# Half of the conv layer's gate units moved ahead of the GLU units, three vector blocks moved behind, and the rows of ln_b and final_g made among the last attention units

## The chip, the cores and the metric

The kernel runs on the 8 cores of one Trainium2 chip, each with its own copy of the program and its own tokens; the cores don't exchange data. The metric is the device time of the slowest core in microseconds, the median over several runs.

## The reference

One inference step of a trunk of two layers on 128 context tokens and 256 latent tokens with 2048 channels. Layer 0 is a mixer of windowed grouped-query attention and neighbourhood attention, layer 1 a convolution module. Ahead of each stands an RMSNorm with a modulation by a conditioning vector. Cut to what matters here:

```python
def modulation(cond, w, b):                      # w: 2048 x 6144, one per layer
    m = (jax.nn.silu(cond) @ w + b)[:, None, :]
    return jnp.split(m, 3, axis=-1)              # shift, scale, gate

def conv_mixer(h, w_in, dw, dw_b, ln_g, ln_b, w_out):
    a, g, z = jnp.split(h @ w_in, 3, axis=-1)    # w_in: 2048 x 6144
    u = a * jax.nn.sigmoid(g)                    # GLU
    u = depthwise_conv(u, dw, width=31) + dw_b
    y = jax.nn.silu(layer_norm(u, ln_g, ln_b)) * jax.nn.silu(z)
    return y @ w_out                             # w_out: 2048 x 2048

for layer in range(DEPTH):                       # DEPTH = 2
    shift, scale, gate = modulation(c, ada_w[layer], ada_b[layer])
    h = rms_norm(x, norm_g[layer]) * (1 + scale) + shift
    out = attn_mixer(h, ...) if layer % 2 == 0 else conv_mixer(h, ...)
    x = x + gate * out
y = rms_norm(x, final_g)
```

All is in float32.

## The kernel before

**The stream.** Every core reads all weights. They come in loads of one megabyte ([128, 2048] float32) into a ring of eight buffers, w_raw. The string PLAN is the order of the 228 loads: "m" are 32 blocks of the modulation matrix of layer 0, "a" are 64 blocks of the other modulation matrices (16 each for gate 0, scale 1, shift 1, gate 1; a48 to a63 are those of gate 1), "w" are the 132 units of the weight matrices. "Place n" below is the n-th letter of PLAN, from 0. SP (SyncE) issues the loads in this order. For a load at place i it waits until PE has used the load at place i - 8. feed(n) in SP's program issues everything up to the unit n, vector blocks ahead of it included. Between two feeds SP waits for other things and issues small DMAs; while it waits there, nothing of the stream is issued.

**Units.** A unit holds 512 rows (four contraction tiles of 128) of a chunk of 512 columns; four units make a chunk. The chunks are, in order, k and v of attention (units 0 to 19), its gate z (20 to 35), q (36 to 51), the output projection O (52 to 67), GLU (68 to 99, pairs of a and g), the conv gate CZ (100 to 115), and the last projection P (116 to 131). O and P go by contraction rows first: their last four units, 64 to 67 in O, complete one column chunk each.

Most units are *split*: ACT copies half of a unit to w_hi in float32r (line 775), DVE subtracts it from the raw data to give w_lo (line 1043), and PE makes three float32r products out of high and low parts (lines 508 to 510). *Direct* halves go to PE as float32 without a split: the second half of each GLU unit (line 498) and all of CZ and P. The latter two use only 64 tokens, and two products run side by side in two column halves of the array (line 491). feed(n) in the programs of ACT and DVE makes their parts of all units below n, each as its data lands, and skips direct halves without a wait.

**Vector blocks.** A block "m" or "a" is four products of the conditioning vector with 128 rows of a modulation matrix into vec_acc (line 440). PE does all blocks that stand in PLAN ahead of a unit before that unit (vectors_to).

**The handover from layer 0 to layer 1.** After each of the units 64 to 67 DVE adds gate times the result to x (update, x_done 1 to 4), and ACT sums the squares of the new x (line 937). After x_done 4: root, reciprocal, a diagonal matrix of 1/rms; PE multiplies x by it (four fills of a PSUM bank, "x1"), DVE makes h1 from each with gain and shift (h1_full), ACT makes h_hi and DVE h_lo from h1 (h1_ready). Before the x1 fills PE does all vector blocks ahead of unit 68, then copies the rows ln_b and final_g to all partitions (repeat_row, line 536), which ACT stores from the bank (line 876). Three PSUM banks ("side") serve all such fills in the order of SIDE_USES. In SP's program stands here:

```python
            feed(U_GLU)
            sp.wait_ge(x_done, 4)
            # two 4 KB rows of dw_b
            feed(U_GLU + 5)
            sp.wait_ge(side_ready, USE["x1", 3] + 1)
            # x moved within SBUF, 256 KB
            feed(W_UNITS)
```

and in DVE's, for each group g of four tiles: modulate (line 1264), wait for h_hi, h_lo (line 1269), and for g = 0 and 1 feed(U_GLU + g + 1).

**The conv layer.** Each pair of GLU chunks gives u (tanh on ACT, product on DVE). PE turns it ("u"), DVE does the depthwise convolution tile by tile (lines 1295 and 1297), PE turns the result back ("c"), then mean ("mu"), variance ("var"), normalisation, swish times gate, and a turn to y2T ("y2"), which P multiplies. LATE says ahead of which unit, counted from U_GLU, PE does each of these. The gate of the layer comes from the last vector ("gate1").

Of the kernel before, what the change touches and what calls it, by code (L numbers as in the profile page):

```python
# [62 lines left out]
PLAN = "m" * 10 + ("ww" + "m" * 8) * 2 + "ww" + "m" * 6 + "ww" + "aaaa" + "wa" * 12 + "w" * 12 + "wwa" * 4 + "www"  # L63
PLAN += "wawaa" * 9 + "waw" + "wwwww" + "a" * 7 + "wwwa" * 9 + "w" * 37
# [44 lines left out]
SIDE_USES += [("shift1", 0)] + [("ln_b", j) for j in range(2)] + [("fin_g", j) for j in range(2)] + [("x1", g) for g in range(4)]  # L109
# [14 lines left out]
def hybrid_trunk(nc, x_seq, cache_k, cache_v, smalls, mods, ada_w, ada_b, weights, rpb_rows,  # L124
                 ln_g, ln_b, dw_b, final_g, y_out, k_new, v_new):
    ctx = ExitStack()
    with ctx:
# [181 lines left out]
        def acc_use(c, t=0):  # L309

            if c >= C_P:
                return C_Z + C_CZ + 2 + c - C_P
            if c >= C_CZ:
                return C_Z + C_CZ + (c - C_CZ) // 2
# [16 lines left out]
        def _(sp):  # L331
# [62 lines left out]
            feed(U_GLU)  # L394
# [4 lines left out]
            feed(U_GLU + 5)  # L399
# [11 lines left out]
        def _(pe):  # L411
# [35 lines left out]
            def unit(u, between=None):  # L447
# [4 lines left out]
                if C_O <= c < C_GLU or c >= C_P or c < 2:  # L452
                    base = U_O if C_O <= c < C_GLU else U_P if c >= C_P else 0
# [8 lines left out]
                for half in range(2):
# [7 lines left out]
                    for i in range(HALF_KT):  # L470
# [24 lines left out]
                        for t in range(sets):  # L495
# [1011 lines left out]
```

## Time and profile before

| | us |
|---|---|
| median of 3 runs | 751.08 |
| the three runs | 750.9, 752.98, 751.08 |
| the profiled execution | 754.16 |
| span of its slowest core, 3 | 752.4 |
| spans of all cores | 745.5 to 752.4 |
| busy PE, DVE, ACT on core 3 | 642.4, 360.7, 272.6 |

The span runs from the first to the last instruction of a core. The profiled execution is one run; its time is 1.8 us more than its span. The DMA line of the page is the busy share of the core's 16 DMA engines, in 40 slices of the span.

### The profile page before, as it was taken

What the parts mean: (1) busy time and instruction counts of PE and PEld (TensorE: products, weight loads), DVE (VectorE), ACT (ScalarE), POOL (GpSimd) and SP (SyncE); (2) the same over time, 40 slices, a digit from 0 to 9 for tenths busy, and PEclk for the clock granted to TensorE, in tenths of its full rate; (3) what the DMA queues carried; (4) which work ended last, traced back from release to release, by engine and by line L of the source; (5) the groups of instructions that cost most, each with busy time, mean ns of one, the idle gap of its engine ahead of it and who ended that gap; (6) DMA issues with size and microseconds to landing.
All of it is one profiled execution on the core that took longest, in us unless ns stands there. A gap on an engine that the chain in (4) does not pass through costs nothing.

```text
span 752.4 us, 8386 instructions; the slowest of 8 cores (745.5 to 752.4 us)
## 1 busy us (share of the span) xinstructions
PE 642.4 (85%) x3234; PEld 397.8 (53%) x3234; DVE 360.7 (48%) x518; ACT 272.6 (36%) x415; POOL 14.5 (2%) x24
## 2 busy tenths in 40 slices
PE   2888787699999997878889999977799998898865
PEld 0454435376676784555555565634355554465433
DVE  1031422434233785576455454752627887984102
ACT  3450302344342864544535434532432323212101
POOL 0001101100000000000000000000000000000001
PEclk9999587799999999989988999997899999999999
DMA  9999999999999999999999999999799999999995
GB/s 268 340 335 334 338 338 339 336 334 339 330 337 338 325 316 337 336 332 335 326 336 311 328 333 345 334 338 341 261 319 335 338 337 342 333 338 338 337 335 190
DMA packets 34785, 246.07 MB, mean 327 GB/s; under 512 B 3949, under 2 KB 3981, under 8 KB 5303
## 3 DMA queue, kind: packets, MB, share of 16 engines
q1 hardware_dynamic: 34410, 244.95, 97.4%
q8 instruction: 26, 0.43, 0.2%
q10 hardware_dynamic: 336, 0.59, 0.2%
q14 instruction: 13, 0.11, 0.1%
HBM read 244.41 MB, written 0.85 MB: 326 GB/s over the span
## 4 chain that ended last, share of the span: by engine, by line
PE 47%; DMA 34%; DVE 11%; ACT 3%; DVEq 2%; ACTq 2%; issue 1%; SPq 0%
DMA w_raw<-in_weights 25%; PE acc L508 9%; PE acc L510 8%; PE acc L509 8%; PE vec_acc L440 6%; DMA w_raw<-in_mods 5%; DVE work L1295 4%; DVE conv_t L1297 3%; PE acc L498 3%; DVE w_lo L1043 3%; PE acc L491 2%; DMA w_raw<-in_ada_w 2%; DMA params_and_consts<-in_smalls 2%; PE side L558 2%; ACT w_hi L775 2%; ACTq L891 2%
## 5 line engine op out<-in xcount | busy, mean ns | idle before, releaser
L1043 DVE TENSOR_TENSOR w_lo<-w_raw,w_hi 128x1024 fp32r<-128x1024 f32 x168 | 198.7, 1225 | 126.1 <-ACT w_hi L775 122.6
L775 ACT ACTIVATE w_hi<-w_raw 128x1024 fp32r<-128x1024 f32 x168 | 169.7, 1052 | 204.5 <-DMA w_raw<-in_weights 193.5
L440 PE MATMUL vec_acc<-w_raw,cond_cols 128*32 128x512 f32 x768 | 101.3, 628 | 14.9 <-DMA w_raw<-in_mods 7.2
L508 PE MATMUL acc<-w_hi,h_hi 128*128 128x512 f32 x192 | 87.8, 457 | 22.5 <-DVE w_lo L1043 21.1
L508 PE MATMUL acc<-w_hi,seq_hi 128*128 128x512 f32 x160 | 67.8, 424 | 15.5 <-DVE w_lo L1043 15.5
L510 PE MATMUL acc<-w_hi,h_lo 128*128 128x512 f32 x192 | 77.8, 405 | 0.0
L509 PE MATMUL acc<-w_lo,h_hi 128*128 128x512 f32 x192 | 77.7, 405 | 0.0
L508 PEld LDWEIGHTS acc<-w_hi,h_hi 128*128 128x128 f32 x192 | 37.4, 195 | 59.9 <-DVE w_lo L1043 30.0
L509 PE MATMUL acc<-w_lo,seq_hi 128*128 128x512 f32 x160 | 65.7, 411 | 0.0
L510 PE MATMUL acc<-w_hi,seq_lo 128*128 128x512 f32 x160 | 65.5, 409 | 0.0
L498 PE MATMUL acc<-w_raw,h 128*128 128x512 f32 x128 | 61.8, 606 | 0.0
L508 PEld LDWEIGHTS acc<-w_hi,seq_hi 128*128 128x128 f32 x160 | 31.8, 198 | 37.1 <-DVE w_lo L1043 23.3
L440 PEld LDWEIGHTS vec_acc<-w_raw,cond_cols 128*32 128x32 f32 x768 | 18.3, 110 | 61.7 <-issue 35.1
L491 PE MATMUL acc<-w_raw,y_t 128*64 128x256 f32 x256 | 31.2, 385 | 13.8 <-DMA w_raw<-in_weights 11.7
L509 PEld LDWEIGHTS acc<-w_lo,h_hi 128*128 128x128 f32 x192 | 37.7, 196 | 8.8 <-issue 2.9
L510 PEld LDWEIGHTS acc<-w_hi,h_lo 128*128 128x128 f32 x192 | 37.6, 196 | 8.8
L1295 DVE TENSOR_TENSOR work<-u_t,params_and_consts 128x1984 f32<-128x1984 f32 x16 | 35.6, 2225 | 7.0 <-ACTq L959 5.8
L1061 DVE COPY vector_rows<-vec_acc 128x512 f32<-128x512 f32 x6 | 4.1, 690 | 69.6 <-PE vec_acc L440 69.4
L1297 DVE TENSOR_REDUCE conv_t<-work 128x64 f32<-128x1984 f32 x16 | 35.5, 2220 | 1.2
L510 PEld LDWEIGHTS acc<-w_hi,seq_lo 128*128 128x128 f32 x160 | 31.6, 198 | 7.8
L509 PEld LDWEIGHTS acc<-w_lo,seq_hi 128*128 128x128 f32 x160 | 31.8, 199 | 7.0
L498 PEld LDWEIGHTS acc<-w_raw,h 128*128 128x128 f32 x128 | 24.7, 193 | 18.7 <-issue 15.9
(174 smaller groups left out, 622.3 us busy)
## 6 DMA issues: line engine op xcount, KB each, us to landing
w_raw<-in_weights SPq DMA_DIRECT2D x131, 1024.0 KB, 15.0
w_raw<-in_ada_w SPq DMA_DIRECT2D x64, 1024.0 KB, 14.1
w_raw<-in_mods SPq DMA_DIRECT2D x32, 1024.0 KB, 21.9
x_seq<-in_x_seq SPq DMA_DIRECT2D x2, 1024.0 KB, 8.3
params_and_consts<-in_smalls SPq DMA_DIRECT2D x1, 1208.0 KB, 13.1
w_raw<-in_weights SPq DMA_DIRECT2D x4, 256.0 KB, 20.8
cache_k_rows<-in_cache_k SPq DMA_DIRECT2D x1, 640.0 KB, 15.3
v<-in_cache_v SPq DMA_DIRECT2D x1, 640.0 KB, 15.6
```

Of the source, the lines that this page charges most:

```text
L440: end = pe.matmul(vec_acc[REP * j:REP * (j + 1)], cs_cols[:, t], raw[:, i % RAW, j * N:(j + 1) * N], start=(b == start), stop=(b == vector ...
L491: end = pe.matmul(acc_of(c)[0][rows, col:col + N // 2], tokens, half_of(raw, W_LOADS[u], n)[:, piece], start=(kt == 0), stop=(kt == KT - 1))
L498: end = pe.matmul(out, h1[:, kt], half_of(raw, W_LOADS[u], n)[:, cols], start=(kt == 0), stop=(kt == KT - 1))
L508: pe.matmul(out, xh, wh, start=(kt == 0), stop=False)
L509: pe.matmul(out, xh, wl, start=False, stop=False)
L510: end = pe.matmul(out, xl, wh, start=False, stop=(kt == KT - 1))
L558: end = pe.matmul(bank[:, t * P:(t + 1) * P], rows[:, f * P:(f + 1) * P], diag[:, t], start=True, stop=True)
L775: act.activation(w_hi[:, hi_slot(n)], half_of(raw, i, n), ACT.Copy).then_inc(hi_ready, 1)
L891: act.drain().then_inc(pt_ready, 1)
L1043: dve.tensor_tensor(half_of(w_lo, i, n), half_of(raw, i, n), w_hi[:, hi_slot(n)].bitcast(F32), ALU.subtract).then_inc(lo_ready, 1)
L1295: dve.tensor_tensor(products, moved, taps.unsqueeze(1).broadcast_to([P, OUT, TAPS]), ALU.mult)
L1297: dve.tensor_reduce(convT[:, f], products, mybir.AxisListType.X, ALU.add)
```

## The change

The 16 units of the conv gate CZ are cut in two: eight (CZA, units 68 to 75, which give the first 1024 columns of the order in which they are packed) stand ahead of GLU (now 76 to 107), eight (CZB, 108 to 115) behind it. CZA needs h1 only. PLAN has a new order of the vector blocks: some of scale 1 and gate 0 come earlier, four in place of seven (a48 to a51) stand ahead of the first unit of the conv layer, and the last three stand between the units 112 and 115. PE leaves the last two blocks that stand ahead of unit 68 until after the x1 fills. The rows of ln_b and final_g are made ahead of the units 62 to 65. DVE makes two groups of h1 ahead of the first h_lo. The tanh of the first gate chunk pair moves from behind the GLU pairs to ahead of them. LATE is adapted.

```diff
-PLAN = "m" * 10 + ("ww" + "m" * 8) * 2 + "ww" + "m" * 6 + "ww" + "aaaa" + "wa" * 12 + "w" * 12 + "wwa" * 4 + "www"
-PLAN += "wawaa" * 9 + "waw" + "wwwww" + "a" * 7 + "wwwa" * 9 + "w" * 37
+PLAN = "m" * 10 + ("ww" + "m" * 8) * 2 + "ww" + "m" * 6 + "ww" + "aaaa" + "wawawaa" * 4 + "w" * 12 + "wwa" * 4 + "www"
+PLAN += "wawa" * 4 + "wawaa" * 5 + "waw" + "wwwww" + "aaaa" + "w" * 8 + "wwwwa" * 8 + "wwwwa" + "wawawa" + "w" * 17
...
+ROWS_AT = {U_O + 10: ("ln_b", 0), U_O + 11: ("ln_b", 1), U_O + 12: ("fin_g", 0), U_O + 13: ("fin_g", 1)}
...
-LATE = [(10, "u", 0), (18, "u", 1), (21, "c", 0), (26, "u", 2), (29, "c", 1), (33, "u", 3), (37, "c", 2), (41, "c", 3)]
-LATE += [(42, "mu", 0), (44, "var", 0), (47, "y2", 0), (50, "gate1", 0), (51, "gate1", 1), (53, "y2", 1)]
+LATE = [(10, "u", 0), (18, "u", 1), (21, "c", 0), (26, "u", 2), (29, "c", 1), (33, "u", 3), (35, "c", 2), (38, "c", 3)]
+LATE += [(38, "mu", 0), (39, "var", 0), (40, "y2", 0), (43, "gate1", 0), (44, "gate1", 1), (46, "y2", 1)]
...
@@ direct
-            return u >= U_CZ or u >= U_GLU and n % 2 == 1
+            return u >= U_CZB or U_CZA <= u < U_GLU or u >= U_GLU and n % 2 == 1
...
@@ SP
-            feed(U_GLU)
+            feed(U_CZA)
             sp.wait_ge(x_done, 4)
...
-            feed(U_GLU + 5)
+            feed(U_CZA + 5)
             sp.wait_ge(side_ready, USE["x1", 3] + 1)
...
@@ PE
+                        elif c == C_CZA:
+                            pe.wait_ge(h1_full, kt // 4 + 1)
...
-            for u in range(FIRST_HEAD + HEADS + 2, U_GLU):
+            for u in range(FIRST_HEAD + HEADS + 2, U_CZA):
+                if u in ROWS_AT:
+                    name, j = ROWS_AT[u]
+                    if j == 0:
+                        pe.wait_ge(lnb_in if name == "ln_b" else fg_in, 16)
+                    repeat_row(name, 1, j, 0 if name == "ln_b" else REP)
                 if u == SHIFT1_AT:
                     columns("shift1", 0, V_SHIFT1, pick_of[:])
                 unit(u)
-            vectors_to(U_GLU)
-
-            pe.wait_ge(lnb_in, 16)
-            for j in range(2):
-                repeat_row("ln_b", 1, j)
-            pe.wait_ge(fg_in, 16)
-            for j in range(2):
-                repeat_row("fin_g", 1, j, REP)
-
+
+            vectors(blocks_before(U_CZA) - 2)
             pe.wait_ge(diag_ready, 4)
...
@@ ACT
+            act.wait_ge(v_sent, 16)
+            for u, (name, j) in ROWS_AT.items():
+                feed(u)
+                store_rows(name, j, lnb if name == "ln_b" else fing)
+            act.drain().then_inc(fing_ready, 1)
             for j in range(4):
-                feed(min(U_O + 14 + j, U_GLU))
+                feed(min(U_O + 14 + j, U_CZA))
                 act.wait_ge(x_done, j + 1)
...
             root(1, small[:, 13:14])

-            act.wait_ge(v_sent, 16)
-            for j in range(2):
-                store_rows("ln_b", j, lnb)
-            for j in range(2):
-                store_rows("fin_g", j, fing)
-            act.drain().then_inc(fing_ready, 1)
...
+            tanh_of(C_CZA + 1, 4)
...
-            tanh_of(C_CZ + 1, 8)
...
@@ DVE
-            for g in range(4):
+            def modulate(g):
+
                 bank = wait_side(dve, "x1", g)
...
+            def low_h1(g):
+
                 dve.wait_ge(h1h_ready, g + 1)
...
+            modulate(0)
+            modulate(1)
+            for g in range(4):
+                low_h1(g)
                 if g < 2:
                     feed(U_GLU + g + 1)
+                    modulate(g + 2)
+
+            silu_gate(C_CZA + 1, 4, z_gate[:, 0:N])
...
-                    feed(u0 + (4, 5, 7, 9)[i])
+                    feed(min(u0 + (4, 5, 7, 9)[i], U_CZB + 2))
                     conv_tile(4 * j + i)
-            silu_gate(C_CZ + 1, 8, z_gate[:, 0:N])
```

The rest adapts chunk numbers, PSUM uses, semaphore counts and the packing of the weights on the host.

## Rows read from the trace of the kernel before

**Rows 1.** The page: header, DMA busy tenths in 40 slices, GB/s.
```profile
span 752.4 us, 8386 instructions; the slowest of 8 cores (745.5 to 752.4 us)
PE 642.4 (85%) x3234; PEld 397.8 (53%) x3234; DVE 360.7 (48%) x518; ACT 272.6 (36%) x415; POOL 14.5 (2%) x24
...
DMA  9999999999999999999999999999799999999995
GB/s 268 340 335 334 338 338 339 336 334 339 330 337 338 325 316 337 336 332 335 326 336 311 328 333 345 334 338 341 261 319 335 338 337 342 333 338 338 337 335 190
```

**Rows 2.** Busy time by window: engines, then granted clock, DMA share, GB/s.
```profile
497.00:503.00 6.00, 4.96 (x16) 3.51 (x20) 3.75 (x5) 1.40 (x3) 0.00 (x0) 0.72 1.00 336
...
540.00:550.00 10.00, 10.00 (x33) 4.75 (x32) 2.45 (x2) 2.47 (x3) 0.00 (x0) 0.88 0.59 182
```

**Rows 3.** Waits of the SP queue: total, times, longest us.
```profile
SPq L401 <- PE side L685: 15.5, 1, 15.5
SPq L398 <- DVEq L1248: 8.4, 1, 8.4
```

**Rows 4.** Timeline of the SP queue: start, us from first to last issue.
```profile
504.88 1.54 SPq L361 DMA_DIRECT2D w_raw<-in_weights  x3
...
528.60 14.33 SPq L361 DMA_DIRECT2D w_raw<-in_weights  x3
```

**Rows 5.** Timeline 455 to 484 us: a row, its copy, a split unit.
```profile
463.84 1.07 PE L536 MATMUL side<-ln_rows,ones 1*64 1x512 f32 x4
464.96 0.60 ACT L876 ACTIVATE ln_g<-side 128x512 f32<-128x512 f32 x1 [3.12 <-PE side L536]
...
474.92 2.00 ACT L775 ACTIVATE w_hi<-w_raw 128x1024 fp32r<-128x1024 f32 x2 [2.06 <-DMA w_raw<-in_weights]
475.63 0.16 PEld L440 LDWEIGHTS vec_acc<-w_raw,cond_cols 128*32 128x32 f32 x8 [0.35 <-issue]
...
477.30 0.50 PE L508 MATMUL acc<-w_hi,y_hi 128*128 128x512 f32 x1 [0.60 <-DVE w_lo L1043]
```

**Rows 6.** Timeline 484 to 513 us: units 66 and 67, update, last vector blocks.
```profile
490.12 1.99 ACT L775 ACTIVATE w_hi<-w_raw 128x1024 fp32r<-128x1024 f32 x2
...
492.47 0.50 PE L508 MATMUL acc<-w_hi,y_hi 128*128 128x512 f32 x1 [2.18 <-DVE w_lo L1043]
...
495.09 0.39 PE L510 MATMUL acc<-w_hi,y_lo 128*128 128x512 f32 x1
...
495.69 1.99 ACT L775 ACTIVATE w_hi<-w_raw 128x1024 fp32r<-128x1024 f32 x2
...
503.46 0.69 DVE L1247 TENSOR_TENSOR residual<-residual,tmp 128x512 f32<-128x512 f32 x1
...
508.77 1.07 PE L440 MATMUL vec_acc<-w_raw,cond_cols 128*32 128x512 f32 x8 [1.71 <-DMA w_raw<-in_ada_w]
...
512.24 1.93 PE L440 MATMUL vec_acc<-w_raw,cond_cols 128*32 128x512 f32 x8 [2.40 <-DMA w_raw<-in_ada_w]
```

**Rows 7.** w_raw's loads, 480 to 560 us: core 3, then core 7.
```profile
DMA to landing us min/median/max: 7.0/13.2/24.6
...
DMA to landing us min/median/max: 5.5/12.9/25.8
```

**Rows 8.** Timeline: DVE's modulate of one group; one direct unit.
```profile
529.24 1.36 DVE L1264 TENSOR_SCALAR h<-side,gain,shift 128x128 f32<-128x128 f32 x4
...
701.72 1.95 PE L491 MATMUL acc<-w_raw,y_t 128*64 128x256 f32 x16 [1.65 <-issue]
```

**Rows 9.** Chain that ended last: attend of two heads in a row.
```profile
402.37 0.67 PE side L639 x6
...
409.01 0.67 PE side L639 x6
```

**Rows 10.** Chain and timeline: turning of the last u, turning of y2.
```profile
659.91 1.17 PE side L694 x8
...
695.68 0.66 PE L722 MATMUL side<-params_and_consts,conv 128*128 128x128 f32 x4
```

More of the change, by code:

```diff
@@ L53 @@
 RAW, SPLIT = 8, 5
-C_KVA, C_KB, C_VB, C_Z, C_Q, C_O, C_GLU, C_CZ, C_P = 0, 1, 3, 5, 9, 13, 17, 25, 29
+C_KVA, C_KB, C_VB, C_Z, C_Q, C_O, C_CZA, C_GLU, C_CZB, C_P = 0, 1, 3, 5, 9, 13, 17, 19, 27, 29
 CHUNKS = 33
 W_UNITS = CHUNKS * GROUPS
-U_Z, U_Q, U_O, U_GLU, U_CZ, U_P = (GROUPS * c for c in (C_Z, C_Q, C_O, C_GLU, C_CZ, C_P))
+U_Z, U_Q, U_O, U_CZA, U_GLU, U_CZB, U_P = (GROUPS * c for c in (C_Z, C_Q, C_O, C_CZA, C_GLU, C_CZB, C_P))
 M_PER = KT // 2
-PLAN = "m" * 10 + ("ww" + "m" * 8) * 2 + "ww" + "m" * 6 + "ww" + "aaaa" + "wa" * 12 + "w" * 12 + "wwa" * 4 + "www"
-PLAN += "wawaa" * 9 + "waw" + "wwwww" + "a" * 7 + "wwwa" * 9 + "w" * 37
+PLAN = "m" * 10 + ("ww" + "m" * 8) * 2 + "ww" + "m" * 6 + "ww" + "aaaa" + "wawawaa" * 4 + "w" * 12 + "wwa" * 4 + "www"
+PLAN += "wawa" * 4 + "wawaa" * 5 + "waw" + "wwwww" + "aaaa" + "w" * 8 + "wwwwa" * 8 + "wwwwa" + "wawawa" + "w" * 17
 A_SCALE1, A_END = KT, 4 * KT
@@ L108 @@
         SIDE_USES.append(("ln_g", _k - HEADS))
-SIDE_USES += [("shift1", 0)] + [("ln_b", j) for j in range(2)] + [("fin_g", j) for j in range(2)] + [("x1", g) for g in range(4)]
-LATE = [(10, "u", 0), (18, "u", 1), (21, "c", 0), (26, "u", 2), (29, "c", 1), (33, "u", 3), (37, "c", 2), (41, "c", 3)]
-LATE += [(42, "mu", 0), (44, "var", 0), (47, "y2", 0), (50, "gate1", 0), (51, "gate1", 1), (53, "y2", 1)]
+ROWS_AT = {U_O + 10: ("ln_b", 0), U_O + 11: ("ln_b", 1), U_O + 12: ("fin_g", 0), U_O + 13: ("fin_g", 1)}
+SIDE_USES += list(ROWS_AT.values()) + [("shift1", 0)] + [("x1", g) for g in range(4)]
+LATE = [(10, "u", 0), (18, "u", 1), (21, "c", 0), (26, "u", 2), (29, "c", 1), (33, "u", 3), (35, "c", 2), (38, "c", 3)]
+LATE += [(38, "mu", 0), (39, "var", 0), (40, "y2", 0), (43, "gate1", 0), (44, "gate1", 1), (46, "y2", 1)]
 SIDE_USES += [(name, i) for _, name, i in LATE] + [("fin", 0)]
@@ L309, in acc_use @@
         def acc_use(c, t=0):
[L311 to L314, printed above, removed]
+            if c >= C_CZB:
+                return C_Z + C_CZB - 1 + (c - C_P + 1 if c >= C_P else 0)
+            if c >= C_CZA:
+                return C_Z + C_CZA + (c - C_GLU + 1 if c >= C_GLU else 0)
             return C_Z + c if c >= C_Z else 2 * c + t
@@ L451, in unit @@
                 g, first = u % GROUPS, u % GROUPS == 0
-                if C_O <= c < C_GLU or c >= C_P or c < 2:
-                    base = U_O if C_O <= c < C_GLU else U_P if c >= C_P else 0
+                gate_chunk = C_CZA <= c < C_GLU or C_CZB <= c < C_P
+                if C_O <= c < C_CZA or c >= C_P or c < 2:
+                    base = U_O if C_O <= c < C_CZA else U_P if c >= C_P else 0
                     n = 4 if base else 2
@@ L459, in unit @@
                     for t in range(sets):
-                        if acc_use(c, t) >= 4 and not (C_CZ <= c < C_P and (c - C_CZ) % 2):
+                        if acc_use(c, t) >= 4 and not (gate_chunk and (c - C_CZA) % 2):
                             pe.wait_ge(acc_of(c, t)[1], acc_use(c, t) // 4)
@@ L727, in fin_sum @@
                 return pe.matmul(fin_bank[:, 0:1], fold[:], small[:, 28 + j:29 + j], start=(j == 0), stop=(j == 3))
-            for u in range(U_GLU, W_UNITS):
+            for u in range(U_CZA, W_UNITS):
                 for at, name, i in LATE:
@@ L1004, in _ @@
             store_y2(0)
-            tanh_of(C_CZ + 3, 9)
+            tanh_of(C_CZB + 1, 9)
             load_root()
@@ L1250, in _ @@
             for j in range(4):
-                feed(min(U_O + 14 + j, U_GLU))
+                feed(min(U_O + 14 + j, U_CZA))
                 if j == 0:
```

24 lines of the change are left out of this document (13 added, 11 removed).

## The prediction, made before the result was known

> **What bounds the kernel.** I read the page first. Its DMA line stands at 9 tenths in every slice but the 29th, while PE is busy 85% and DVE and ACT about half [rows 1]. So the stream of 228 one-megabyte loads sets the time, and a change counts only by what it does to that stream. At the 335 GB/s of a full slice [rows 1] one load takes 1.049 MB / 335 = 3.13 us. Next I read busy time by window: of the stretch 540 to 550 us the DMA engines were busy 0.59, a hole of 4.1 us, the only large one [rows 2]. It lies where the attention layer hands over to the conv layer. The waits of the SP queue come third: SP stood 8.4 us at L398 (for x_done 4) and 15.5 us at L401 (for the fourth x1 bank) [rows 3]. The timeline shows why neither emptied the stream: when SP was released from the first wait and issued w68 at 504.88 [rows 4], the vector blocks a53 and a54 had not yet landed (PE took them at 508.77 and 512.24 as they came [rows 6]). The first hole came later, because w70 freed its slot only at 542.6, when the last of the three issues that begin at 528.60 was made [rows 4].
>
> A load that finds the queue empty lands 7.0 us after its issue on this core, 5.5 us on core 7 (the minima of issue to landing) [rows 7]. So a buffer must be given back 7 us before the load that takes it is due to land, or the stream has a hole. The eight buffers are 8 x 3.13 = 25.0 us of stream, which leaves 18 us from the landing of a load to the end of its use.
>
> The Trainium skill (DMA: Bandwidth & Descriptors, Anatomy of one DMA) has a fit of 2.0 us plus bytes over 436e3 for its SWDGE path; by it one megabyte would take 4.4 us as an estimate, where the rows have 5.5 to 7.0 us on a busy chip, and each hole below would be 1.1 to 2.6 us smaller. The rows' figure is used.
>
> **1. The first hole: SP's wait with less ahead of it.** The code of the wait stays: SP issues all that stands ahead of the first unit of the conv layer, waits for x_done 4, issues two small rows of dw_b, and goes on. What stands ahead changes: before, seven vector blocks (places 148 to 154 of PLAN), after, four (148 to 151), since three are moved behind. a54 at place 154 landed at 512.2, so place 151 is due at 502.8 and place 152, now w68, is due at 505.9. It can't land before x_done 4 + 0.7 (DVE's last add starts at 503.46 and takes 0.69, so 504.15, to the issue at 504.88) + 7.0. Were x_done 4 where it was, this alone is 504.15 + 0.7 + 7.0 - 505.9 = 6.0 us of empty stream.
>
> **2. The rows ahead of units 62 to 65.** They make x_done 4 later. PE now makes the row of ln_b or final_g ahead of unit u, and ACT does feed(u), which splits the units below u only, and then waits for that row. So ACT can split unit u only when PE is through with unit u-1 and with the row: the two take turns. Queued behind ACT's store are the split of u, DVE's low part and PE's unit; the update of x waits for them all. From the rows: row start to ACT's copy 1.1 us (463.84 to 464.96), copy 0.6, ACT's split to the unit's first matmul 2.4 (474.92 to 477.30) [rows 5], the unit 3.0 (492.47 to 495.5) [rows 6]; less 0.1 of overlap, 7.1 us for a unit, where before they came at 3.1, the pace of the stream. The first row can start at 475.6, after unit 61 (the block a47 started there [rows 5]). The fourth starts at 475.6 + 3 x 7.1 = 496.9, and ACT splits unit 65 from 498.7. The next two splits follow at 5.6 us each, held by the update and its square as before (490.12 to 495.69), to 509.9; from the split of unit 67 to x_done 4 it was 504.15 - 495.69 = 8.5 us [rows 6]. So x_done 4 = 518.4, and w68 lands at 518.4 + 0.7 + 7.0 = 526.1, against 505.9: a hole of 20.2 us. Bounds: if the rows cost nothing, 6.0 us (4.5 with the 5.5 us landing).
>
> **3. The clock in that stretch.** PE is then about half busy for 40 us. Before, behind units 65 and 66 with their waits, the granted clock of 497 to 503 us was 0.72, so part of it was at the lower level of 1.2 GHz [rows 2]. At that level unit 67's work takes up to twice as long; the 8.5 us from its split to x_done 4 are 1.6 more than 2.4 + 3.0 + 1.5 (the two adds of the update). That one is in the 8.5 us above. I add one more such unit, 1.6 us; bounds 0 and all of the five others at the lower level with the four rows doubled, 5 x 1.6 + 4 x 1.1 = 12.4 us.
>
> **4. The second hole: units 70 and 71 behind the split of w76.** The x1 banks and the first two groups of h1 are made without a wait, so w68 and w69 run when they land. But DVE does low_h1(0), then feed(U_GLU + 1), then modulate(2). That feed now skips the direct units and waits for the split of w76, eight places behind w68. Unit 70 needs the third group of h1. From the landing of w76: split 2.4 (as above), modulate(2) 1.4, a wake-up of 0.1, the direct unit 1.95, all from [rows 8] but the split = 5.8 us; only then can w78 be issued into the buffer of w70, and it lands 7.0 us later, 12.8 us after w76, where 2 x 3.13 = 6.3 is due: 6.5 us. Unit 71 waits for w77 in the same way, one load later, and adds nothing. Unit 70 after such a wait may run at the lower clock; 0.9 of its 1.95 us is added, half the doubling. Bounds: 5.0 (landing of 5.5) and 8.5. Had before's order been kept with w68 and w69 there, the same feed found its data landed.
>
> **5. What goes.** The hole of 4.1 us goes with the order that made it: -4.1. The eight direct units need no split and take PE 1.95 us against 3.13 of stream [rows 8], so after the second hole PE catches up at once; PE's own lateness costs nothing.
>
> **6. The reordered vector blocks in front of the heads.** The first chunk of q is complete four loads later (w39 at place 94, before 90), while w50 is at place 112 in both. So the heads there run at two loads each, 6.3 us, in place of 7.8. Undisturbed heads come 6.6 us apart (402.37 to 409.01) [rows 9] and up to 8 where a q is turned, so they fall behind by some us against the 18 allowed. Bounds 0 and 3 us; I take 1.
>
> **7. Behind.** The last GLU unit is at place 198, w116 which needs y2 at 212: 14 loads, 43.8 us. Before, the turning of the last u started at 659.91 and that of y2 at 695.68, 35.8 us [rows 10], some 2 us behind the last GLU unit. With the unit up to 12 us behind its landing this chain ends 6 us late against 18 allowed: 0 us. The direct units that were the cover (sixteen) are now eight and three vector blocks. Unless the chain ran over 12 us longer there is no hole, and the 15 last units catch up 1.2 us each. The end, 8 us behind the last landing, is the same work: 0.
>
> The DMAs that are issued are the same in number and size; only their order changes.
>
> **Sum.** 20.2 + 1.6 + 6.5 + 0.9 + 1.0 - 4.1 = +26.1 us. The profiled execution took 754.16 us (its span 752.4), so 780.3 by its measure; it lies 3.1 us over the median of the three runs, 751.08. By the median: 777.
>
> **Rivals.** (a) *The rows hide.* If ACT's turn-taking costs nothing (for it: in those units PE's first matmul comes only 2.4 us behind ACT's start, so the pipeline is short; against it: the order in the code has no way round), the sum is 6.0 + 6.5 - 4.1 = +8.4, 759.5; with the short landing +5.4, 756.5. 12%. (b) *The clock stays low from unit 62 on*: 10.8 more than step 3 has (12.4 for 1.6), 0.9 more for unit 70, 2 more for the heads: 791. 12%. The Trainium skill (TensorE: Matmul & The Clock Gate, Loop structure matters more than you think) says that matmuls with long waits between them run cold; the low clock of [rows 2] agrees, and by that rule (b) is what happens. (c) *Faster*: the direct units need h1 alone, no low part and no split, so they start at once, give buffers back at 1.95 us each and close the hole of 4.1 us: 747. The point that decides is x_done 4: SP must be released by 505.9 - 7.7 = 498.2, 6 us before the 504.15 of before and with nothing in the change that makes it earlier; and modulate(2) would have to be free of w76. 5%. (d) *It comes out even*, a hole of about 4 us for one of 4.1: 2%. (e) Steps 1 to 4 hold and the conv chain of step 7 makes a third hole of some 5 us: 782. 4%. My forecast, 777: 65%.
>
> **Numbers.** The range reaches from (a) with the short landing to (b): 758 to 792. Faster by over 0.3% (which is about what a measurement of this kernel tells from no change) 0.05, within it 0.02, slower 0.93.
>
> **What the profile after would show.** Step 1 and 2: the DMA share near zero for 15 to 20 us around 505 to 525, SP's wait for x_done 4 over 20 us, and its wait for x1 short; in units 62 to 65 ACT's ln_b and final_g copies some 7 us apart, each followed by a split. Step 4: PE idle for over 20 us between the second and the third direct unit, DVE's third modulate right behind the low part of w76, and a second hole of 6 to 8 us some 30 us behind the first. Step 6: a share under 0.9 near 400. Step 7: from there on DMA at 9 to the last slice. I am wrong if SP's wait for x_done 4 is no longer than before, or if the direct units run in one row.

## The result, and the profile after

The changed kernel took 791.06 us, median of 6 runs (777.16 to 800.62); the kernel before, run beside it, 751.88 us (746.15 to 754.75). The ratio is 1.039, 95% interval 1.0285 to 1.0496. This ratio, like those further down, leaves out runs in which one die fell behind at a lower clock (the medians don't); the three that are left here took 777.16, 777.62 and 787.73 us, the last being the profiled one. The forecast was 777.

The spans of the cores come first, because they tell which cores may be read for the change itself. Span, then mean granted clock, of the kernel after:

```profile
core 0: 769.4 us, clock 0.924
core 1: 773.5 us, clock 0.932
core 2: 786.0 us, clock 0.888
core 3: 780.4 us, clock 0.890
```

Cores 4 to 7 took 773.6, 770.2, 775.6 and 771.6 us, at 0.920, 0.925, 0.902 and 0.904. Before, all cores lay at 745.5 to 752.4 [rows 1]. Cores 0, 1, 4 and 5 are 769.4 to 773.6 now; cores 2 and 3 are longer by another 7 to 17 us at a lower clock. The page is of core 2 (header and the slices that answer to [rows 1]; PEclk is the granted clock in tenths):

```profile
span 786.0 us, 8393 instructions; the slowest of 8 cores (769.4 to 786.0 us)
...
PEclk9999778799999988878888899779599999998799
DMA  8999999999999999999979899609699999999995
GB/s 264 342 346 344 336 339 345 344 310 340 344 339 331 331 322 345 346 341 342 299 280 301 277 312 348 248 0 288 261 293 331 344 346 348 324 345 345 347 329 204
```

What is new is in the DMA line. One slice is empty, its left neighbour is at 6, and two slices on there is another 6. The 21st and the 23rd slice (393 to 452 us) are low as well, at 7 and 8, in a long row of slices in which PEclk is at 7 or 8.

Core 1, at full clock up to 470 us, is the clean one for the two holes. Busy time by window (engines, granted clock, DMA share, GB/s), against [rows 2]:

```profile
490.00:500.00 10.00, 7.80 (x24) 5.06 (x24) 2.36 (x2) 2.60 (x4) 0.00 (x0) 0.66 0.35 147
500.00:510.00 10.00, 6.67 (x22) 5.11 (x23) 7.22 (x9) 4.29 (x6) 0.00 (x0) 0.83 0.00 0
510.00:520.00 10.00, 5.66 (x33) 2.92 (x31) 5.97 (x11) 4.26 (x9) 0.00 (x0) 1.00 0.00 0
520.00:530.00 10.00, 7.98 (x68) 5.40 (x70) 3.43 (x9) 0.63 (x1) 0.00 (x0) 1.00 0.93 281
530.00:540.00 10.00, 1.47 (x14) 0.72 (x10) 0.00 (x0) 0.00 (x0) 0.00 (x0) 0.78 1.02 306
540.00:550.00 10.00, 0.00 (x0) 0.00 (x0) 0.00 (x0) 0.00 (x0) 0.00 (x0) 0.50 1.01 395
550.00:560.00 10.00, 4.61 (x24) 2.96 (x26) 6.91 (x13) 4.72 (x6) 0.00 (x0) 0.52 0.23 97
560.00:570.00 10.00, 10.00 (x84) 7.00 (x80) 1.05 (x2) 2.39 (x4) 0.00 (x0) 1.00 0.92 308
```

The first hole is 6.5 + 10 + 10 + 0.7 = 27.2 us. The second is 7.7 + 0.8 = 8.5 us. Between them lies a stretch, from 531.5 to 550, in which PE, DVE and ACT all do nothing while the stream runs full: the buffers fill with direct units that nobody may start. The waits of SP on core 1 (total, times, longest), against [rows 3]:

```profile
SPq L362 <- PE acc L495: 72.6, 23, 27.2
SPq L399 <- DVEq L1250: 29.4, 1, 29.4
...
SPq L402 <- PE side L687: 1.4, 1, 1.4
```

L399 is the wait for x_done 4, 8.4 us before and 29.4 now; L402, the fourth x1 bank, fell from 15.5 to 1.4; and the longest wait for a buffer of a direct unit (L495) is 27.2, which is unit 70.

**Where the first hole comes from.** ACT's timeline on core 1 (start, duration, operation), against the row, the copy and the split of [rows 5]:

```profile
479.88 0.60 ACT L878 ACTIVATE ln_b<-side 128x512 f32<-128x512 f32 x1 [6.01 <-PE side L540]
480.38 1.99 ACT L777 ACTIVATE w_hi<-w_raw 128x1024 fp32r<-128x1024 f32 x2
489.19 0.60 ACT L878 ACTIVATE final_g<-side 128x512 f32<-128x512 f32 x1 [6.82 <-PE side L540]
489.68 1.99 ACT L777 ACTIVATE w_hi<-w_raw 128x1024 fp32r<-128x1024 f32 x2
498.90 0.60 ACT L878 ACTIVATE final_g<-side 128x512 f32<-128x512 f32 x1 [7.23 <-PE side L540]
```

Each copy waits for PE's row, each split stands right behind the copy: the taking of turns that step 2 described. But the four copies (the first at 471.38) are 8.5, 9.3 and 9.7 us apart, not 7.1. PE's timeline of one such turn shows the rest:

```profile
482.74 0.79 PE L512 MATMUL acc<-w_hi,y_hi 128*128 128x512 f32 x1 [2.90 <-DVE w_lo L1045]
483.33 0.63 PE L513 MATMUL acc<-w_lo,y_hi 128*128 128x512 f32 x1
...
487.60 0.54 PE L514 MATMUL acc<-w_hi,y_lo 128*128 128x512 f32 x1
488.07 1.07 PE L540 MATMUL side<-ln_rows,ones 1*64 1x512 f32 x4
```

and the windows of the same stretch the clock:

```profile
482.00:484.00 2.00, 1.26 (x3) 1.07 (x4) 1.82 (x2) 0.37 (x1) 0.00 (x0) 0.50 1.02 348
484.00:486.00 2.00, 2.00 (x6) 1.52 (x6) 0.00 (x0) 0.00 (x0) 0.00 (x0) 0.50 1.00 348
```

PE waits 2.9 us for ACT and DVE, and the unit that follows runs wholly at a granted clock of 0.50, the 1.2 GHz level: its matmuls start 0.43 us apart (483.33, 483.76), and the unit takes 482.74 to 488.1 = 5.4 us where the sum had 3.0. This turn is 9.3 us from row to row, 2.2 longer than forecast, and the 2.4 us of the unit make up all of it. The next turn (9.4 us) is like it. In the first (8.6 us) the unit was at 0.54 over 474 to 477 us and back at full speed for its end. Where such a unit kept the full clock, the turn had the length of the forecast: 7.0 us in the first turn on core 0 of the second experiment below (rows at 469.19 and 476.21 us, granted clock 1.00 between them).

**Where the second hole comes from.** DVE's timeline on core 1:

```profile
521.13 2.88 DVE L1267 TENSOR_SCALAR h<-side,gain,shift 128x128 f32<-128x128 f32 x8 [1.25 <-PE side L687]
...
552.69 1.23 DVE L1045 TENSOR_TENSOR w_lo<-w_raw,w_hi 128x1024 fp32r<-128x1024 f32 x1 [27.86 <-ACT w_hi L777]
553.83 1.36 DVE L1267 TENSOR_SCALAR h<-side,gain,shift 128x128 f32<-128x128 f32 x4
```

Two groups modulated (x8), one low part, then 27.86 us of nothing until w76 has been split, and only then modulate(2). PE's third direct unit follows it, 23.91 us idle:

```profile
529.53 1.95 PE L495 MATMUL acc<-w_raw,h 128*64 128x256 f32 x16 [2.02 <-DMA w_raw<-in_weights]
555.39 6.81 PE L495 MATMUL acc<-w_raw,h 128*64 128x256 f32 x42 [23.91 <-DVEq L1270]
```

### The profile page after: what moved, and what is told of

It is laid out like the page before. It is cut to its first block, busy times and chain, and to the rows that moved or that the text cites. A ratio compares the mean times of both kernels' runs of the same rounds, so it can differ in the third digit from the quotient of the medians.

```text
span 786.0 us, 8393 instructions; the slowest of 8 cores (769.4 to 786.0 us)
## 1 busy us (share of the span) xinstructions
PE 666.6 (85%) x3234; PEld 415.0 (53%) x3234; DVE 360.9 (46%) x518; ACT 274.3 (35%) x415; POOL 14.3 (2%) x24
## 3 DMA queue, kind: packets, MB, share of 16 engines
q1 hardware_dynamic: 34410, 244.95, 91.7%
## 4 chain that ended last, share of the span: by engine, by line
PE 60%; DMA 22%; DVE 11%; ACT 4%; DVEq 2%; issue 1%; ACTq 0%; SPq 0%
DMA w_raw<-in_weights 13%; PE acc L512 11%; PE acc L513 10%; PE acc L514 10%; PE vec_acc L441 9%; DMA w_raw<-in_mods 7%; PE acc L495 5%; PE acc L502 3%; DVE work L1309 3%; DVE conv_t L1311 3%; DVE w_lo L1045 3%; DMA params_and_consts<-in_smalls 2%; PE side L562 2%; PE side L643 2%; ACT w_hi L777 2%; PE side L550 1%
## 5 line engine op out<-in xcount | busy, mean ns | idle before, releaser
L441 PE MATMUL vec_acc<-w_raw,cond_cols 128*32 128x512 f32 x768 | 104.3, 644 | 9.6 <-DMA w_raw<-in_mods 5.7
L512 PE MATMUL acc<-w_hi,h_hi 128*128 128x512 f32 x192 | 92.0, 479 | 12.2 <-DVE w_lo L1045 12.0
L514 PE MATMUL acc<-w_hi,h_lo 128*128 128x512 f32 x192 | 79.9, 416 | 0.0
L513 PE MATMUL acc<-w_lo,h_hi 128*128 128x512 f32 x192 | 79.9, 416 | 0.0
L512 PEld LDWEIGHTS acc<-w_hi,h_hi 128*128 128x128 f32 x192 | 39.2, 204 | 49.4 <-issue 22.0
L495 PE MATMUL acc<-w_raw,h 128*64 128x256 f32 x256 | 33.5, 413 | 27.5 <-DVEq L1270 23.7
L513 PEld LDWEIGHTS acc<-w_lo,h_hi 128*128 128x128 f32 x192 | 39.6, 206 | 9.9 <-issue 4.1
L514 PEld LDWEIGHTS acc<-w_hi,h_lo 128*128 128x128 f32 x192 | 39.4, 205 | 8.6
L512 PE MATMUL acc<-w_hi,y_hi 128*128 128x512 f32 x64 | 32.2, 503 | 13.0 <-DVE w_lo L1045 13.0
L495 PEld LDWEIGHTS acc<-w_raw,h 128*64 128x64 f32 x256 | 20.2, 149 | 43.1 <-issue 30.7
L495 PE MATMUL acc<-w_raw,y_t 128*64 128x256 f32 x256 | 31.7, 398 | 7.5 <-DMA w_raw<-in_weights 6.7
## 6 DMA issues: line engine op xcount, KB each, us to landing
cache_k_rows<-in_cache_k SPq DMA_DIRECT2D x1, 640.0 KB, 15.5
```

What stands on the lines that cost most here:

```text
L441: end = pe.matmul(vec_acc[REP * j:REP * (j + 1)], cs_cols[:, t], raw[:, i % RAW, j * N:(j + 1) * N], start=(b == start), stop=(b == vector ...
L495: end = pe.matmul(acc_of(c)[0][rows, col:col + N // 2], tokens, half_of(raw, W_LOADS[u], n)[:, piece], start=(kt == 0), stop=(kt == KT - 1))
L512: pe.matmul(out, xh, wh, start=(kt == 0), stop=False)
L513: pe.matmul(out, xh, wl, start=False, stop=False)
L514: end = pe.matmul(out, xl, wh, start=False, stop=(kt == KT - 1))
```

## The experiments

Eleven kernels ran. Those of one group shared a chip and the runs of the kernel before. "The three orders" below are the three places where the changed kernel makes something wait: ACT's rows, SP's wait, DVE's modulates.

**First group: one order at a time, and all three, in the kernel after.** The kernel before took 762.78 us here (761.53 to 765.77). The mean clocks of the two dies differ on this chip, so holes are compared first and medians only roughly.

*The rows.* ACT splits unit u before it waits for the row made ahead of unit u; PE's order stays.

```diff
             for u, (name, j) in ROWS_AT.items():
-                feed(u)
+                feed(u + 1)
                 store_rows(name, j, lnb if name == "ln_b" else fing)
```

> The changed kernel with ACT splitting unit u before it stores the row made ahead of unit u (feed(u + 1) for feed(u)); nothing else. Theory (the turn-taking of ACT and PE in units 62 to 65 makes x_done 4 late, and SP's wait empties the stream): the four rows no longer cost a pipeline each, x_done 4 comes some 14 us and more earlier, and the first hole shrinks from about 24 to 28 us to 5 to 6 us, which is the wait with three blocks less ahead of it; the second hole stays at 7 to 8 us. The time falls by 16 to 22 us against the changed kernel, to 1.01 to 1.015 of before. Rival (the hole is the shorter cushion alone, whatever the rows do): within 3 us of the changed kernel.

Measured: 778.83 us (775.77 to 783.62), 1.021 of before by the medians, above the 1.01 to 1.015 expected. The changed kernel didn't run on this chip, so the fall against it can't be given in time, only in holes. ACT's copies on core 0:

```profile
480.54 0.60 ACT L878 ACTIVATE final_g<-side 128x512 f32<-128x512 f32 x1 [1.45 <-PE side L540]
...
484.49 0.60 ACT L878 ACTIVATE final_g<-side 128x512 f32<-128x512 f32 x1 [1.46 <-PE side L540]
```

They are 4 us apart (the two before them 5), where the changed kernel has 8.5 to 9.7. The first hole fell to 6.1 + 2.0 = 8.1 us on core 0 (windows 490:500 and 500:510) and the second stayed (530:540):

```profile
490.00:500.00 10.00, 8.92 (x40) 5.77 (x40) 7.31 (x10) 3.34 (x6) 0.00 (x0) 0.83 0.39 134
500.00:510.00 10.00, 8.21 (x74) 5.32 (x68) 4.42 (x14) 1.56 (x4) 0.00 (x0) 1.00 0.80 318
...
530.00:540.00 10.00, 4.54 (x27) 2.93 (x28) 6.91 (x13) 4.66 (x6) 0.00 (x0) 0.55 0.25 81
```

Over the eight cores the first hole is 6.8 to 10.5 us, where 5 to 6 were expected. So the taking of turns is some 18 us of the first hole (26.2 on core 0 of the changed kernel), and 8 us of it is something else, step 1 above all.

*SP's wait.* The five issues that stand behind the wait for x_done 4 go ahead of it.

```diff
-            feed(U_CZA)
+            feed(U_CZA + 5)
             sp.wait_ge(x_done, 4)
 ...
-            feed(U_CZA + 5)
             sp.wait_ge(side_ready, USE["x1", 3] + 1)
```

> The changed kernel with SP issuing w68 to w72 before its wait for x_done 4 and the two dw_b rows; nothing else. Theory: the late rows still hold the buffers of units 64 to 67, so a hole stays, but it is that of the ring, with each load some 6 to 7 us behind the unit that frees its buffer; the stream gains 10 to 13 us against the changed kernel, to about 1.02 of before. Rival (SP's wait is a bystander, the buffers bind): under 3 us gained. Second rival (SP's wait is the whole hole): over 20 us gained.

Measured: 786.1 us (784.99 to 807.93). The first hole on core 0 is in pieces, 4.1 + 5.3 + 3.5 + 1.8 = 14.7 us from 490 to 530; the second stays, 5.3. Where SP no longer waits, each load still waits for its buffer, which the slow units give back late: SP could issue the five at 493.99, 503.31, 506.85, 514.00 and 515.0 us, where the stream wants one each 3.13 us. The wait itself was thus only the last link: with the rows where they are, moving it takes away 11.5 of the 26.2 us.

*The modulates.* All four groups of h1 ahead of the split of the GLU weights.

```diff
@@ DVE, and in the same way ACT
             for g in range(4):
                 low_h1(g)
                 if g < 2:
-                    feed(U_GLU + g + 1)
                     modulate(g + 2)
+            feed(U_GLU + 2)
```

> The changed kernel with all four groups of h1 made before DVE and ACT wait for the data of w76 and w77; nothing else. Theory: the direct units 68 to 75 run without a gap as they land, the second hole of 7 to 8 us is gone, the first stays: 6 to 8 us faster than the changed kernel. Rival (unit 70 waits for its own load or for PE, not for the split of w76): no change.

Measured: 782.63 us (780.25 to 784.64). The first hole is whole (core 0: 5.5 + 10 + 10 = 25.5 us), the second gone, its windows full:

```profile
500.00:510.00 10.00, 8.15 (x24) 5.95 (x24) 7.39 (x9) 4.00 (x7) 0.00 (x0) 0.70 0.00 0
510.00:520.00 10.00, 6.54 (x29) 3.74 (x28) 5.34 (x8) 3.67 (x8) 0.00 (x0) 0.83 0.00 1
520.00:530.00 10.00, 9.16 (x80) 6.18 (x80) 7.86 (x22) 2.73 (x5) 0.00 (x0) 1.00 0.97 327
530.00:540.00 10.00, 4.14 (x36) 2.15 (x34) 0.56 (x1) 0.00 (x0) 0.00 (x0) 1.00 1.01 285
```

*All three edits together.*

> All three edits together in the changed kernel. Theory: no hole is left at the handover, not even the one of 4 us that the kernel before has, so this is 1 to 4 us faster than before (ratio 0.995 to 0.999) if the order of vector blocks in front of the heads costs nothing, and equal to it if that costs 1 to 3 us. Rival (the eight units less behind GLU leave the conv chain uncovered, a third cost): slower than before by 3 us or more with a hole or waits of PE near y2.

Measured: 757.21 us, median of six runs (754.28 to 784.79), against 762.78. There is no hole at the handover on any core:

```profile
490.00:500.00 10.00, 8.47 (x36) 5.81 (x40) 7.33 (x10) 3.54 (x7) 0.00 (x0) 0.83 1.00 340
500.00:510.00 10.00, 8.21 (x76) 5.25 (x70) 7.03 (x20) 2.82 (x6) 0.00 (x0) 1.00 1.00 347
```

The loss at the handover therefore lies in the three orders. The split of the gate and the new places of the blocks behind it cost nothing that this shows.

On cores 0 to 3 the two kernels don't overlap, at the same mean clocks (0.887 to 0.916 here, 0.888 to 0.906 before): their spans are 738.2 to 745.7 us in all six runs, 747.8 to 753.2 in all seven of before, 6.6 us less by the medians. That is more than closing a hole of 1 to 4 us can give, and no profile of the kernel before was taken on this chip, so what else is in it stays open.

**Second group: one part of the change, put into the kernel before.** The kernel before took 757.52 us here (750.92 to 774.32).

*Four blocks ahead of SP's wait instead of seven.*

```diff
-PLAN += "wawaa" * 9 + "waw" + "wwwww" + "a" * 7 + "wwwa" * 9 + "w" * 37
+PLAN += "wawaa" * 9 + "waw" + "wwwww" + "a" * 4 + "wwwa" * 9 + "wa" * 3 + "w" * 34
```

> The kernel before with one edit, in PLAN: four vector blocks of gate 1 in place of seven ahead of the conv layer, the other three spread behind the GLU units. Theory (step 1 of the prediction): w68 is now at place 152 and can't land before x_done 4 + 0.7 + 5.5 to 7.0 us, so a hole of 4.5 to 6 us opens near 503 us; the later hole of 4.1 us near 540 shrinks or goes since PE is done with the blocks earlier. Net +1 to +3 us (ratio 1.001 to 1.004). Rival: the stream has enough ahead of it and this gains the 4 us.

Measured: 760.33 us (749.89 to 776.02); ratio 1.0012, 95% 0.9953 to 1.0071. The hole is there, 5.5 us on core 4, and the old one at 540 is gone (shares of 0.99 and more from there on):

```profile
490.00:500.00 10.00, 10.00 (x58) 4.57 (x58) 4.12 (x9) 2.56 (x7) 0.00 (x0) 0.84 0.45 153
```

Cores 0 to 5 have 4.6, 7.0, 3.6, 5.4, 5.5 and 6.8 us; cores 6 and 7, at 0.81 for the 100 us before it, have 8.4 and 11.7. By itself the shorter cover trades a hole of 0.4 to 4.1 us (the cores of the kernel before) for one of 4 to 7. The rival falls, since the hole came; the interval is too wide to tell the expected +1 to +3 us from nothing.

*The rows ahead of the units 62 to 65.*

```diff
+ROWS_AT = {U_O + 10: ("ln_b", 0), U_O + 11: ("ln_b", 1), U_O + 12: ("fin_g", 0), U_O + 13: ("fin_g", 1)}
 ...
+            for u, (name, j) in ROWS_AT.items():
+                feed(u)
+                store_rows(name, j, lnb if name == "ln_b" else fing)
```

> The kernel before with the rows of ln_b and final_g made ahead of units 62 to 65 and stored by ACT before it splits that unit, as in the change; nothing else. Theory (step 2): each of the four units takes 7 to 10 us in place of 3.1, x_done 4 comes 14 to 24 us later; with seven blocks ahead the hole in front of w68 is 10 to 20 us and the old hole of 4.1 us goes: +7 to +16 us (ratio 1.01 to 1.02). Rival (the copies hide in the gaps of the stream's pace): within 1 us of before.

Measured: 769.94 us (759.08 to 771.88); ratio 1.0111, 95% 1.0026 to 1.0197. ACT's four copies on core 0 (the second at 477.89) are 9.6, 8.4 and 9.2 us apart, so the slow turn is a thing of this order alone and not of the new plan:

```profile
468.27 0.60 ACT L875 ACTIVATE ln_b<-side 128x512 f32<-128x512 f32 x1 [3.75 <-PE side L537]
...
486.27 0.60 ACT L875 ACTIVATE final_g<-side 128x512 f32<-128x512 f32 x1 [5.89 <-PE side L537]
...
495.48 0.60 ACT L875 ACTIVATE final_g<-side 128x512 f32<-128x512 f32 x1 [6.73 <-PE side L537]
```

The hole is 5.5 + 5.3 + 6.0 = 16.8 us there, in pieces of one load each (shares 0.45, 0.47, 0.40 in the windows from 490 to 520).

*The new order of the blocks in front of the heads.*

```diff
-... + "aaaa" + "wa" * 12 + "w" * 12 + "wwa" * 4 + "www"
-PLAN += "wawaa" * 9 + "waw" + ...
+... + "aaaa" + "wawawaa" * 4 + "w" * 12 + "wwa" * 4 + "www"
+PLAN += "wawa" * 4 + "wawaa" * 5 + "waw" + ...
```

> The kernel before with the new order of the vector blocks ahead of and among the heads alone (the front part of PLAN). Step 6 of the prediction: the heads up to w50 fall behind further; a hole of 0 to 3 us near 400 us, 1 us taken. Rival: a gain, since PE has fewer blocks among the k and v units.

Measured: 765.27 us (754.49 to 769.04). This is two answers. Core 0, at full clock, and then core 2, at 0.81, in the same execution:

```profile
400.00:410.00 10.00, 10.00 (x59) 6.43 (x55) 5.10 (x14) 5.38 (x13) 0.00 (x0) 1.00 1.02 334
```

```profile
400.00:410.00 10.00, 10.00 (x47) 6.69 (x44) 4.87 (x11) 5.43 (x13) 0.00 (x0) 0.81 0.72 233
410.00:420.00 10.00, 10.00 (x52) 6.49 (x51) 4.57 (x11) 5.25 (x9) 0.00 (x0) 0.81 0.82 269
```

At full clock nothing is lost. At 0.81 the heads fall behind and cost 8.5 us between 380 and 460. Part of that is the order. Over 400 to 420 us cores 2 and 3 lack 4.6 and 4.0 us here. Eight cores in the kernels with the old front order were at 0.81 from 360 to 480 us as well (6 and 7 of the experiment with four blocks, 0 and 1 of the next experiment, 0, 1, 4 and 5 of the second kernel of the third group), and they lack at most 0.3 us over 400 to 420. From 360 to 480 they lack 2.5 to 5.7 us in all, against 8.7 and 8.1 here.

*SP's issues ahead of its wait, in the kernel before.*

```diff
-            feed(U_GLU)
+            feed(U_GLU + 5)
             sp.wait_ge(x_done, 4)
```

> The kernel before with SP issuing w68 to w72 before its wait for x_done 4. Theory: in the kernel before that wait empties nothing, because a53 and a54 are still on their way; the hole at 540 us is that of unit 70's buffer. So no change within 0.3%. Rival (SP's waits cost here too): 2 to 4 us gained.

Measured: 756.71 us (748.63 to 770.85); ratio 0.9973, 95% 0.9928 to 1.0019. The time is inconclusive: the hole it could remove is 1 to 4 us and the interval is wider. The profile hints at a gain: between 520 and 550 us cores 0 to 4 lack at most 0.7 us, cores 5 to 7 1.0 to 2.7.

**Third group: step 1 by itself, and whether the mended kernel beats the one before.** The kernel before took 757.14 us here (745.38 to 770.05). Where the expectations say "the rows a unit later", or "ahead of units 63 to 66", the edit is that of the first experiment: PE makes each row where it did, and ACT splits the unit ahead of storing it. "The first" and "the one before it" are the first kernel of this group.

> This is the kernel after with all three orders changed back at the handover: the rows ahead of units 63 to 66 instead of 62 to 65, SyncE's feed(U_CZA + 5) ahead of its wait for x_done 4, and all four modulates ahead of the feed of the third GLU weight. Theory: the holes at the handover (about 25 and 7 us in the kernel after) are gone, the old hole of the kernel before (4 us) too, so the DMA queues run through: 4 to 8 us less than the kernel before, a ratio of 0.990 to 0.996. Rival: the 4 us come back elsewhere (the front order, a PE that is the bound once the loads run through), and it is equal to the kernel before, a ratio of 0.998 to 1.003.

Measured: 765.72 us (745.78 to 774.76), ratio 0.9946, 95% 0.988 to 1.0013. The handover windows are full again on every core (at most 0.5 us missing). But the ratio does not exclude 1, and the shortest runs are equal, 745.78 against 745.38. So on this chip the gain is not shown, where cores 0 to 3 of the first group's chip had 6.6 us. The gain of 4 us was read from one core; in the profile of before the other seven lost 0.4 to 3.3 us there. The median is above that of before; in most runs of both a pair of cores had a mean clock under 0.89, and the next kernel shows why that doesn't hit both alike.

> As the one before it, with the front of the weight order taken from the kernel before (the vector blocks between the heads as they stood). Theory: at the full granted clock the front order costs nothing, so the two are equal within 0.3%; where a pair of cores falls to the middle granted clock (0.81) during the heads, this one has smaller holes there between 370 and 460 us and is up to 5 us shorter. Rival: the front order costs 1 us or more at any clock, and this one is faster by that in every run.

Measured: 762.45 us (755.36 to 771.45). Core 0 stood at 0.81 between 370 and 460 us and lost 5.4 us there (share 0.94) with the front order of the kernel before; the changed kernel's cores 2 and 3 lost 11.4 and 8.1 us in the same stretch. So the old order loses there too, but less, as expected. Cores 2 and 3, at full clock there, lack at most 0.9 us from 360 to 480 us, and core 2 had a span of 739.2: the rival, a cost at any clock, falls.

Ahead of the heads it is the other way round. Core 6 of this kernel, then core 6 of the one before it, both at 0.81:

```profile
200.00:260.00 60.00, 60.00 (x255) 41.35 (x254) 16.68 (x15) 18.50 (x21) 0.00 (x0) 0.81 0.74 270
```

```profile
200.00:260.00 60.00, 60.00 (x261) 40.93 (x259) 17.31 (x15) 16.56 (x18) 0.00 (x0) 0.81 0.99 315
```

From 140 to 310 us the four cores with the old front order that were at 0.81 throughout lack 12.2 to 16.8 us (two here, two in the last experiment of the second group), the eight with the new order 1.3 to 9.0. So the new front order saves time at 0.81 between 200 and 260 us and costs time at 0.81 among the heads. Which kernel comes out longer depends on when the clock is down.

And one hole came back at the handover with all three orders mended. On cores 0, 1, 4 and 5, which were at 0.81 up to 490 us, 5.1 to 7.6 us are lacking between 500 and 530, on the other four none. Core 0:

```profile
510.00:520.00 10.00, 8.21 (x49) 5.58 (x49) 5.08 (x13) 1.65 (x5) 0.00 (x0) 0.86 0.62 243
```

In the kernel before with SP's issues first, which has seven blocks there, cores 0 and 1 came from the same clock and lack at most 0.3 us. Whether the four blocks or the rows make the difference is not separated.

> The kernel after with the rows a unit later and the modulates ahead of the feed, but SyncE's wait for x_done 4 where the change left it, four blocks ahead of it. It is step 1 of the prediction by itself. Theory: one hole at the handover of 6 to 8 us (the wait's end at about 502 to 505 us and the landing behind it), no second one at 540 to 570, so 2 to 5 us above the kernel before and 5 to 8 above the first of this call. Rival: the four blocks last until x_done 4 once the rows are no longer late, there is no hole over 2 us, and it is as fast as the first of this call.

Measured: 774.18 us, median of four (757.21 to 778.84); the profiled execution took 757.21, where the mended kernel's took 753.58. One hole at the handover, on core 0 5.9 + 3.8 = 9.7 us, and none behind:

```profile
490.00:500.00 10.00, 7.20 (x24) 5.36 (x24) 6.49 (x8) 3.44 (x7) 0.00 (x0) 0.84 0.41 145
500.00:510.00 10.00, 8.21 (x68) 4.70 (x69) 6.39 (x18) 2.19 (x5) 0.00 (x0) 0.99 0.62 233
```

Over the eight cores it is 8.4 to 11.9 us, more than the 6 to 8 expected. Its rival, that four blocks are enough once the rows are early, falls. The edit that sets it apart from the kernel with all three edits is SP's wait alone.

## Why the prediction was right, and where its terms were off

The forecast of 777 us is the time of two of the three runs in the ratio (777.16, 777.62), and both large mechanisms are those that were named. But not every term has the size that the sum gave it, and part of the agreement is one error against another.

**Step 1 (four blocks ahead of the wait)** was there and of that size by itself: 6.0 forecast, 3.6 to 7.0 measured in the kernel before on cores 0 to 5. In the changed kernel with the rows mended it is larger, 8.1 and 9.7 on core 0. A turn of 4 to 5 us is still over the 3.13 of the stream, and SP waits longer for x_done 4: 20.4 and 22.0 us on core 0, 18.0 to 19.7 on those six cores.

**Steps 2 and 3 (the rows; the clock)** had the mechanism right and the size wrong. The failed term is step 3's 1.6 us: the forecast took one more unit at the lower clock level and set all of them only as its upper bound. The units 63 and 64 ran at 0.50 throughout, 62 and 65 for some two thirds, while 66 and 67 kept the full clock. And the size for one unit was too small: a whole unit at 0.50 took 5.4 us for 3.0, which is 2.4 more, not 1.6. From the first row to x_done 4 core 1 took 470.2 to 517.8 = 47.6 us, where 475.6 to 518.4 = 42.8 and the 1.6 for the clock were forecast: 3.2 more. It is the three turns, 27.3 us from first to fourth row for 21.3; what follows the fourth was a little shorter, 20.3 for 21.5, since unit 67, slow before, was not slow now. The hole was 27.2 on core 1 and 26.1 to 27.8 on cores 0, 4 and 5, against 20.2 + 1.6 = 21.8, 5.4 more. The clock accounts for the 3.2; the other 2.2 are not taken apart. Rival (b), the low clock from unit 62 on, was half right: the clock fell in the units 62 to 65 and came back in the rows of 478.8 and 488 us between them. The page TensorE: Matmul & The Clock Gate of the Trainium skill (Loop structure matters more than you think), which says that matmuls with long waits between them run cold, agrees with the 0.50 of 482 to 486 us, behind a wait of 2.9 us; behind the waits of 1.3 and 2.6 us ahead of units 66 and 67 the granted clock was 1.00 (507 to 510 and 513 to 516 us).

**Step 4 (unit 70 behind the split of w76)** held: forecast 6.5 + 0.9 = 7.4, measured 8.5 on core 1 and 7.3 to 8.4 on cores 0, 4, 5 and 7; the third experiment took it away by itself. The chain is as written: w76's low part at 552.69, modulate(2) at 553.83, the direct unit at 555.39, and the next load after that.

**Step 5** held: no hole of the old kind remains at the old place in any kernel with the new order, though on most cores it had been smaller than the 4.1 of the profiled core.

**Step 6 (blocks in front of the heads)** was put at 1 us. It is 0 at full clock: core 1 has DMA shares of 0.98 to 1.01 from 370 to 460. (w50 is at place 113 after the change, not at 112 in both as the step has it.) On cores at the middle clock it is large, as on core 2 of the profiled run:

```profile
400.00:410.00 10.00, 10.00 (x48) 5.74 (x46) 5.45 (x14) 5.17 (x10) 0.00 (x0) 0.81 0.63 217
410.00:420.00 10.00, 10.00 (x51) 6.44 (x48) 4.27 (x10) 4.93 (x11) 0.00 (x0) 0.81 0.87 295
```

The nine windows from 370 to 460 lack 11.4 us in all there, and core 2's span is 12.5 us over core 1's. That is why the profiled run took 787.73. The forecast had no such case but for the 2 us that rival (b) gave the heads. Of the 11.4 and 8.1 us on cores 2 and 3, the old front order loses 2.5 to 5.7 at that clock too.

**Step 7** held: behind the second hole the DMA line stays at 9 to the last slice.

**What set the error off.** The two holes are 35.7 us on core 1, which had 1.4 at the handover before: 34.3 more, yet its span grew by 23.1 (750.4 to 773.5). The difference is the rate of the stream. Its queue moved the same 244.95 MB on core 1, with the DMA engines busy for 97.5% of 750.4 us before and 93.3% of 773.5 after: 731.6 and 721.7 us, 9.9 less. On cores 0, 4 and 5 it is 8.2, 10.3 and 10.4 less, and with that the spans come out within 1.3 us on all four. Over 20 to 460 us, at a DMA share of 0.99 or more in both, core 1 moved 331 GB/s before and 337 after; cores 0, 4 and 5 went from 334 or 335 to 338 or 339. Kernels with the old front order ran at 335 to 340 on other chips, on cores at full clock, so this is not shown to be the change's doing. What makes the stream 1 to 2% faster in one profile than in another stays open. No step of the forecast had it. Without it the sum of the measured holes would be over 30 us, and the 777 would have been too low by some 8 to 10: that it was met is in this part luck.

The lower end of the range, 758, is not the 756.5 that rival (a) gives with the short landing; nothing hangs on it here.

## What to carry to other kernels

When a step is moved, write down the order of each engine around its new place: the loss here came from three lines that made an engine wait for something later in the stream (ACT's row ahead of its split, SP's wait with less ahead of it, DVE's weight feed ahead of a modulate), while the change of the computation's order was free at full clock. Price a taking of turns between PE and another engine with both levels of the clock in every turn, not in one: a turn here was 7.0 us at the upper level and 9.3 at the lower. Price an order of work for the clock of 0.81 too, since at full clock the two front orders were equal. And read a hole over all cores before a gain is booked on closing it: the profiled core had 4.1 us of it, most others 1 to 2.5.

## What the runs showed of the hardware

- A granted clock of 0.81, between the two levels, held for long stretches on pairs of cores: cores 2 and 3 from about 286 to 445 us of the profiled run, cores 6 and 7 of the first kernel of the last group between 160 and 310. It is the same 0.81 in windows of 1 and of 0.5 us, and PE's matmuls start 0.26 us apart in it (403.05, 403.31, 403.58), against 0.23 at full and 0.43 at the lower level. PE was busy 94% of that time on core 3. The kernel before has such cores in its runs too, with mean clocks down to 0.816. The Trainium skill (TensorE: Matmul & The Clock Gate, Part 1: The HAM clock gate) has a peak-current limit that takes a whole die to 13/16, 0.8125, of the clock while three of its cores run dense matmuls. The level agrees. The extent doesn't: over 286 to 445 us the other two cores of that die, 0 and 1, had a mean of 0.98, with a PE 90% busy on core 0 (142.91 of 159 us). In this profile the level goes by pairs of cores; in that of the last kernel of the third group all four cores of a die, 0 to 3, were at 0.81 from 160 to 310 us.
- It costs time only where PE has no slack against the stream. Among the heads, between 370 and 460 us, cores 2 and 3 of the changed kernel lost 11.4 and 8.1 us; from 310 to 320 us core 2 stood at 0.81 too, with a DMA share of 1.00. From 200 to 260 us the share at 0.81 was 0.99 with one order of the vector blocks and 0.74 with the other.
- The lower level comes and goes within one turn of 9.3 us: 0.50 in the unit (482 to 486 us), 1.00 in the row behind it (488 to 490 us).
